# Two attentions with a mask product on TensorE, output copies on ScalarE, and later loads of the memory cache

**Profiler page.** The page is one execution under the profiler, slowest core; times in us unless marked ns, Lnnn a source line. Parts: engine busy times, 40 slices in busy tenths (PEclk is TensorE's granted clock), DMA queues, the critical chain, the costliest instruction groups (busy, mean ns, idle before and its releaser), DMA issues. The chain is left out here.

```text
span 1580.5 us, 28897 instructions
## 1 busy us (share of the span) xinstructions
PE 1466.6 (93%) x10382; PEld 1233.3 (78%) x10382; DVE 837.2 (53%) x1668; ACT 643.5 (41%) x1657; POOL 168.1 (11%) x227
## 2 busy tenths in 40 slices
PE   5999988899999999999999679995879999997998
PEld 5898954787878787878787557773559999997998
DVE  6486856565656565657574544665772232234221
ACT  5245436455545555555554431324242333333211
POOL 0000010020202020303020220252000000000000
PEclk9999969999999999999999878997899999999999
DMA  7132197332313131313130060607042333321331
GB/s 243 27 84 54 45 7 19 80 98 76 88 51 93 48 93 47 92 49 91 51 93 18 1 221 3 238 32 261 1 109 80 97 89 84 102 80 38 106 105 46
DMA packets 207649, 127.90 MB, mean 81 GB/s; under 512 B 66302, under 2 KB 193143, under 8 KB 207519
## 3 DMA queue, kind: packets, MB, share of 16 engines
q1 hardware_dynamic: 207526, 126.38, 32.6%
HBM read 120.05 MB, written 6.37 MB: 80 GB/s over the span
## 5 line engine op out<-in xcount | busy, mean ns | idle before, releaser
L1572 PE MATMUL bank<-keys_high,turned 128*128 128x512 f32 x1024 | 356.0, 408 | 1.4 <-DVE turned L1986 1.4
L1757 ACT ACTIVATE arena<-bank 128x512 f32<-128x512 f32 x256 | 153.3, 599 | 254.6 <-PE bank L1572 254.4
L1572 PEld LDWEIGHTS bank<-keys_high,turned 128*128 128x128 f32 x1024 | 192.6, 188 | 53.4 <-issue 4.1
L1986 DVE TENSOR_TENSOR turned<-bank,turned 128x256 fp32r<-128x256 f32 x258 | 109.2, 424 | 217.4 <-ACT turned L1750 217.0
L1572 PE MATMUL bank<-keys_low,turned 128*128 128x512 f32 x512 | 202.0, 395 | 0.0
L1992 DVE TENSOR_REDUCE arena<-arena 128x4 f32<-128x512 f32 x256 | 172.9, 676 | 0.0
L2816 PE MATMUL bank<-h_high,ffn_high 128*128 128x260 f32 x704 | 142.5, 284 | 3.0 <-DVE h_low L2874 3.0
L2816 PE MATMUL bank<-h_low,ffn_high 128*128 128x260 f32 x704 | 142.8, 284 | 0.0
L2816 PE MATMUL bank<-h_high,ffn_low 128*128 128x260 f32 x704 | 142.1, 284 | 0.0
L2816 PEld LDWEIGHTS bank<-h_high,ffn_high 128*128 128x128 f32 x704 | 109.4, 190 | 3.1 <-issue 3.1
L1572 PEld LDWEIGHTS bank<-keys_low,turned 128*128 128x128 f32 x512 | 96.6, 189 | 16.8
(11 more groups left out here) (533 smaller groups left out, 2944.8 us busy)
## 6 DMA issues: line engine op xcount, KB each, us to landing
arena<-in_cache_mla_ckv SPq DMA_DIRECT2D x256, 128.0 KB, 2.0
arena<-in_ffn_w_gate SPq DMA_DIRECT2D x22, 512.0 KB, 4.0
arena<-in_ffn_w_up SPq DMA_DIRECT2D x22, 512.0 KB, 5.2
arena<-in_ffn_w_down SPq DMA_DIRECT2D x16, 704.0 KB, 4.7
arena<-in_w_in SPq DMA_DIRECT2D x16, 512.0 KB, 3.9
arena<-in_cache_mla_kpe SPq DMA_DIRECT2D x256, 32.0 KB, 1.8
arena<-in_x_prompt SPq DMA_DIRECT2D x8, 512.0 KB, 7.2
arena<-in_w_mix_out SPq DMA_DIRECT2D x2, 2048.0 KB, 11.6
```

The source lines that it names most:

```text
L1572: last = nc.tensor.matmul(bank[2 + n % 2][:], t[:, (2 * part + k) * P:(2 * part + k + 1) * P], w[wpart][:, k, :], start=(m == 0), stop=(m ...
L1757: nc.scalar.activation(square[n % 2], keys[:], ACT.Square)
L1986: nc.vector.tensor_tensor(t[:, KL:2 * KL], bank[n % 2][:, 0:KL], t[:, 0:KL].bitcast(F32), ALU.subtract).then_inc(p_e, 1)
```

**Timings so far.**

- time, median of 3 runs: 1580.2 us (1579.73 to 1583.69)
- span of the profiled execution (the profile gives no other time of it): 1580.5 us
- TensorE matmul busy: 1466.6 us (93%)
- VectorE busy: 837.2 us (53%)
- ScalarE busy: 643.5 us (41%)
- GpSimd busy: 168.1 us (11%)
- first and last exponential of the two attentions: 206.9 and 1109.0 us

**Task.**

```python
def mla_prompt_attention(q_nope, q_pe, c, k_pe, p):
    ...
        s = mla_scores(qn, qp, k_nope, k_pe)
        q_pos = i * Q_BLOCK + jnp.arange(Q_BLOCK)
        s = jnp.where(key_pos[None, :] <= q_pos[:, None], s, -jnp.inf)
        pr = jax.nn.softmax(s, axis=-1).astype(v.dtype)
        return jnp.einsum('bhqk,bkhd->bqhd', pr, v)
...
def mem_attend(h, k, v, p):
    bsz, t = h.shape[:2]
    q = rms_norm((h @ p['mem_wq']).reshape(bsz, t, MEM_HEADS, MEM_HD), p['mem_qn_g'])
    s = jnp.einsum('bthd,bmhd->bhtm', q, k).astype(F32) * (MEM_HD ** -0.5)
    pr = jax.nn.softmax(s, axis=-1).astype(v.dtype)
    o = jnp.einsum('bhtm,bmhd->bthd', pr, v).reshape(bsz, t, MEM_DIM)
    return o @ p['mem_wo']
```

**Change tried.** In both attentions the copies of the outputs go from VectorE to ScalarE, one item later, and VectorE normalises an item before it does the work beside. In the causal attention the mask is no longer added by VectorE: TensorE accumulates the product of the identity and the mask table into the last 128 columns of the scores. The loads of the cached memory keys and values go from the end of the block ahead of the memory attention to the start of the memory attention's own block; the one of the keys waits for no store, the one of the values for both stores.

```diff
                         if rope_of:
                             qp, kp = rope_of(h)
-                            last = nc.tensor.matmul(bank[n % 3][:, 0:nk], qp[:, t * P:(t + 1) * P], kp[:, 0:nk], start=False, stop=True)
+                            last = nc.tensor.matmul(bank[n % 3][:, 0:nk], qp[:, t * P:(t + 1) * P], kp[:, 0:nk], start=False, stop=not causal)
+                        if causal:
+                            last = nc.tensor.matmul(bank[n % 3][:, nk - P:nk], ident, con[:, C_CAUS:C_CAUS + P], start=False, stop=True)
                         last.then_inc(a_s, 1)
...
             def _(act):
                 table(act)
-                for n in range(n_items + 3):
+                for n in range(n_items + 4):
+                    m = n - 4
+                    if 0 <= m < n_items:
+                        h, t = items[m]
+                        act.wait_ge(a_o, m + 1)
+                        nc.scalar.activation(dst_of(h, t), bank[outs[m % len(outs)]][:, 0:P], ACT.Copy).then_inc(a_oe, 1)
...
                         dve.wait_ge(a_s, n + 1)
-                        if causal:
-                            diag = bank[n % 3][:, nk - P:nk]
-                            st(nc.vector.tensor_tensor(diag, diag, con[:, C_CAUS:C_CAUS + P], ALU.add))
                         if n >= 3:
                             dve.wait_ge(a_exp, n - 2)
...
-                    m = n - 3
-                    if 0 <= m < n_items:
-                        h, t = items[m]
-                        dve.wait_ge(a_o, m + 1)
-                        nc.vector.tensor_copy(dst_of(h, t), bank[outs[m % len(outs)]][:, 0:P]).then_inc(a_oe, 1)
-                    if beside:
-                        beside.step(dve, n, n_items + 2)
                     m = n - 1
                     if 0 <= m < n_items:
                         nk = keys_of(items[m][1]) * P
                         dve.wait_ge(a_exp, m + 1)
                         st(nc.vector.reciprocal(total[:, m % 3:m % 3 + 1], total[:, m % 3:m % 3 + 1]))
                         nc.vector.tensor_scalar(prob[:, m % 3, 0:nk], prob[:, m % 3, 0:nk], total[:, m % 3:m % 3 + 1], None, ALU.mult).then_inc(a_pn, 1)
+                    if beside:
+                        beside.step(dve, n, n_items + 2)
...
             sp.dma_start(io["p_mem_v"].rearrange("o b (t p) h w -> p (o b t) (h w)", p=P), mv).then_inc(m_out, 16)
-            sp.wait_ge(m_out, 32)
-            sp.wait_ge(m_kt, 2)
             sp.wait_ge(z6["out"], 16)
-            sp.dma_start(ks8, io["cache_mem_k"].rearrange("o b (t p) h w -> p (o b t) (h w)", p=P)).then_inc(ks_in, 16)
-            sp.dma_start(vs8, io["cache_mem_v"].rearrange("o b (t p) h w -> p (o b t) (h w)", p=P)).then_inc(vs_in, 16)
...
     class OutWeights:
         @staticmethod
         def loads(sp):
-            pass
+            sp.dma_start(ks8, io["cache_mem_k"].rearrange("o b (t p) h w -> p (o b t) (h w)", p=P)).then_inc(ks_in, 16)
+            sp.wait_ge(m_out, 32)
+            sp.dma_start(vs8, io["cache_mem_v"].rearrange("o b (t p) h w -> p (o b t) (h w)", p=P)).then_inc(vs_in, 16)
```

**After the run.** The edit saved 1.1% of the run time.

The changed kernel took 1562.35 us (median of 4 runs, 1560.47 to 1564.54) against 1579.97 us before (1578.39 to 1583.69): ratio 0.9888, 95% interval 0.987 to 0.9906, 17.6 us faster. The profiled executions have spans of 1561.1 and 1580.5 us.

A forecast was written before the change was run, and what follows sets the result against it. It took TensorE as the slower partner in the causal attention and nearly the limit in the memory attention after the change; 10 + 1 + 5 - 2 = 14 us saved, so about 1566 us, range 1559 to 1573.

The forecast's parts named there:

- Ten us from the meeting of the engines: Ahead of the memory attention: with the loads inside it, engines meet at about 1068.6 us, scores start at 1069, 10 us saved.
- One us for a TensorE that had been idle: First memory-attention scores: they ran on a TensorE long idle, and starting them sooner was counted as 1 us saved.
- Five us from the memory attention, through ScalarE taking the copies: Memory attention: ScalarE takes copies one item later, ending the VectorE-TensorE mutual wait; half that idle time, 5 us, saved.
- Two us lost in the causal attention, by a mask product on TensorE: Causal attention: mask products cost slower TensorE nearer 5 us, up to 10; VectorE's relief returns about 3; 2 us lost.
- No new wait from loads that overlap the attention: Memory attention: the cache loads overlap it, and keys and values are read only after it, so no new wait was seen.

**Why the prediction was right, and where it was short.**

I forecast 1566 us, a gain of 14 us, within 1559 to 1573; it was 1562.35 us, a gain of 17.6 us. At the end of a block all engines meet: none goes on before the last, the DMA queue included, is done. **Main cause: the cache loads no longer stand in front of the meeting of the engines ahead of the memory attention.** With the loads moved alone the kernel went from 1578.7 to 1568.03 us, ratio 0.9932, and the time from VectorE's last work to the first memory scores from 10.5 to 0.3 us. The second cause is that VectorE normalises an item before it copies an output; that order alone gave ratio 0.9942, and 4.7 us less in the memory attention. Both together, with mask and copies left on VectorE, gave 0.9878, as much as the full change (0.9888). Point by point:

- *Ten us from the meeting of the engines.* Right: 10.2 us between the two traces. But it was not one wait. The store of the memory values held the meeting for 4.6 us (measured by putting that wait alone back), and the rest, 5.6 us, was the DMA queue issuing the two cache loads. Before, that issue took 0.38 and 4.96 us. Moving the loads behind the meeting took both off the path.
- *One us for a TensorE that had been idle.* Right in kind and near in size. After 11.4 us of idling the six score instructions ran in 2.90 us, after 1.2 us in 1.53 us; with the store wait alone put back, 5.8 us of idling gave 2.90 us again. Over the whole attention the start after idling cost 0.9 us in the old order (39.2 us, and 38.3 with the loads moved alone) and 2.0 to 2.3 us in the new one (34.1 with the store wait put back and 34.5 with the order alone, against 32.1 and 32.2). The granted clock in the 5 us from 1079 us was 0.55 before, where 0.5 is 1.2 GHz and 1.0 is 2.4 GHz, and 1.00 in the 5 us from 1066.7 us after. The Trainium skill, "TensorE: Matmul & The Clock Gate", Part 1, names these two levels, the lower for an idle engine; the trace agrees, with a mean of 0.55 over the 5 us after the idle time.
- *Five us from the memory attention, through ScalarE taking the copies.* The size was near: the attention went from 39.2 to 32.1 us, and the order of VectorE's work alone took 4.7 us off it with a slow start and 6.1 us with the loads moved too (38.3 to 32.2), about 1 us of either a second fall of the clock that the old order had and the new one hadn't. TensorE's wait for normalised rows fell by two thirds, 9.1 to 2.8 us, where I counted on half. The reason was half wrong. I wrote that ScalarE is free enough to take the copies and that the loop then turns without the mutual wait. Yet with the copies back on VectorE, but behind the normalising, the memory attention took 32.2 us and the kernel 1563.04. The wait lay in the order: the copy, which waits for TensorE's output, stood ahead of the normalising, which TensorE waits for. Giving the copies to ScalarE took them out of that place as well; that the gain came, though a free ScalarE was not what it needed, was luck. With the copy first an item took 1.72 us, with the normalising first 1.37.
- *Two us lost in the causal attention, by a mask product on TensorE.* This is the term that was furthest off: that stage took 76.9 us before and 76.6 after, so no loss shows. The 16 mask products do cost TensorE time (0.32 us each from start to start at full clock, 0.59 at half), and with the mask back on VectorE the stage took 73.5 us, so about 3 us may be their net price. I counted on the earlier normalising to pay for part of that; with the mask on VectorE the new order took this stage from 76.9 to 76.6 us, and from 78.9 to 75.9 where the loads were moved too, so whether it paid is not settled. The kernel's time was 1562.35 us with the mask on either engine, and equal code varies by 2 us in this stage, so the split stays open.
- *No new wait from loads that overlap the attention.* Right: the load of the values is issued at 1071.31 us, and the next block, which reads the caches, lasts as long as before (first product to the next block's first, 59.5 us before and 59.4 after).

Of the 3.6 us that the forecast fell short, 2.3 stand in the causal attention and 1.1 in the memory attention with its clock, by the two profiled executions. As equal code varies by 2 to 3 us from one execution to another, that split is not shown.

**What to carry to other kernels.**

Where all engines meet at the end of a block, read what the DMA-issuing engine does last: a wait for a store, or the mere issue of a large load, holds up every engine there; one block later it cost nothing that showed here. Within a software pipeline, put the step that another engine waits for ahead of the step that waits for that engine; try this before moving work to a third engine. And undo the parts of a change one by one: here two of four moves made the whole gain, and the two that moved work between engines earned nothing that could be measured.

**What the runs showed of the hardware that was not expected.**

The issue of a 4 MB load is not always 0.38 us. Behind another 4 MB load issued 0.4 us earlier it took 4.96, 5.00 and 5.04 us (before, store wait put back, new order alone); issued 4.3 to 4.7 us after the other it took 1.47 to 2.97 us (five kernels). The engine that issues is held for that time, and at a meeting all others with it. What holds it, no run tested.

VectorE's normalising of 128 x 256 numbers takes 0.35 us, but while GpSimd splits the output weights (9.4 us in one stretch, four instructions) its instructions grow. Rows of GpSimd (POOL) and VectorE in the memory attention after the change:

```profile
1074.10 9.44 POOL L2564 TENSOR_TENSOR memory_out_low<-arena,memory_out_high 128x1024 fp32r<-128x1024 f32 x4 [21.79 <-ACT memory_out_high L2581]
...
1076.25 0.36 DVE L1130 TENSOR_SCALAR arena<-arena,stats 128x256 f32<-128x256 f32 x1
...
1078.10 0.88 DVE L1130 TENSOR_SCALAR arena<-arena,stats 128x256 f32<-128x256 f32 x1
...
1079.94 1.40 DVE L1130 TENSOR_SCALAR arena<-arena,stats 128x256 f32<-128x256 f32 x1
...
1081.96 1.73 DVE L1130 TENSOR_SCALAR arena<-arena,stats 128x256 f32<-128x256 f32 x1
...
1084.31 0.35 DVE L1130 TENSOR_SCALAR arena<-arena,stats 128x256 f32<-128x256 f32 x1
```

GpSimd's four instructions end at 1076.46, 1078.82, 1081.19 and 1083.54 us; the three long normalisings end at 1078.98, 1081.34 and 1083.69, each 0.15 to 0.16 us behind one of them. The Trainium skill, "SBUF — State Buffer", section "Who interferes with whom", counts `tensor_scalar`, which this is, among the VectorE instructions that can take a pair of ports shared with GpSimd when their operands allow it, and says that whoever issues first holds the pair for the whole instruction while the other is blocked. The rows fit that, and no run here took GpSimd's work away to test it.

In that stretch the new order gains less evenly. From normalising to normalising the items took 2.57, 1.85, 1.84, 2.02 and 2.35 us after, and 2.16, 2.48, 2.36 and 2.36 us before (a fifth, 2.87 us, ran in part at the lower clock); with the store wait put back, in the new order too, they took 3.02, 2.36, 2.36 and 2.36.
